# Log decays as three bf16 parts: TensorE's decay products from fp32 to accumulated bf16

### What does this kernel compute?

```python
g = -jnp.exp(dn_a_log) * jax.nn.softplus(dn_a + dn_dt_bias)     # log decay, [B,T,4]
...
G = jnp.cumsum(gc, axis=-1)                                      # within a chunk
diff = G[..., :, None] - G[..., None, :]
decay = jnp.where(causal, jnp.exp(jnp.where(causal, diff, 0.0)), 0.0)
...
rhs = jnp.concatenate([vc * bc[..., None], k_beta * jnp.exp(G)[..., None]], axis=-1)
...
S = S * jnp.exp(g_last)[..., None, None] + jnp.einsum("bhid,bhie->bhde", k_dec, v_new)
```

### What does the change do?

POOL now splits `g4` into three bf16 tiles, `gh[:, 0..2]`, each the rounding of what the ones before it leave (five more POOL instructions per chunk, each waiting for the one before; `g_ready` is set by the last). TensorE's products take the three parts one after the other into the same accumulation, with a bf16 copy of the mask, made once. The four fp32 decay products of a chunk become twelve bf16 ones, the two fp32 products of `CUM` six.

```diff
+        gh = sb("gh", [128, 3, 4], BF16)
+        mask_bf = sb("mask_bf", [128, 128], BF16)
...
+            e.tensor_copy(out=mask_bf[:], in_=maskLE[:])
...
+            def split_g(m):
+
+                e.wait_ge(S["g_part"], 5 * m + 1)
+                e.tensor_copy(out=gh[:, 0], in_=g4[:]).then_inc(S["g_part"], 1)
+                e.wait_ge(S["g_part"], 5 * m + 2)
+                tt(g4[:], g4[:], gh[:, 0], ALU.subtract).then_inc(S["g_part"], 1)
+                e.wait_ge(S["g_part"], 5 * m + 3)
+                e.tensor_copy(out=gh[:, 1], in_=g4[:]).then_inc(S["g_part"], 1)
+                e.wait_ge(S["g_part"], 5 * m + 4)
+                tt(g4[:], g4[:], gh[:, 1], ALU.subtract).then_inc(S["g_part"], 1)
+                e.wait_ge(S["g_part"], 5 * m + 5)
+                e.tensor_copy(out=gh[:, 2], in_=g4[:]).then_inc(S["g_ready"], 1)
...
-                    tt(g4[:], sp8[:, 4:8], nA[:, layer(m), :], ALU.mult).then_inc(S["g_ready"], 1)
+                    tt(g4[:], sp8[:, 4:8], nA[:, layer(m), :], ALU.mult).then_inc(S["g_part"], 1)
                     e.wait_ge(S["lnk_ready"], m + 1)
                     tt(neglbr[:], sp8[:, 0:4], lnk[:], ALU.add).then_inc(S["neglbr_ready"], 1)
+                    split_g(m)
...
                     for h in range(4):
-                        ins = mm(P[:, h * 128:(h + 1) * 128], g4[:, h:h + 1].broadcast_to([128, 128]), maskLE[:],
-                                 start=False, stop=(h == 3))
+                        for i in range(3):
+                            ins = mm(P[:, h * 128:(h + 1) * 128], gh[:, i, h:h + 1].broadcast_to([128, 128]), mask_bf[:],
+                                     start=False, stop=(h == 3 and i == 2))
...
-                    mm(bank[:, 0:4], maskLE[:], g4[:])
-                    mm(bank[:, 4:8], ones_f[:].broadcast_to([128, 128]), g4[:]).then_inc(a_sem("CUM", it, "filled"), 1)
+                    for i in range(3):
+                        mm(bank[:, 0:4], mask_bf[:], gh[:, i], start=(i == 0), stop=(i == 2))
+                    for i in range(3):
+                        ins = mm(bank[:, 4:8], ones_bf[:].broadcast_to([128, 128]), gh[:, i], start=(i == 0), stop=(i == 2))
+                    ins.then_inc(a_sem("CUM", it, "filled"), 1)
```

More of the change, by code:

```diff
@@ L31 @@
     "halo_set", "halo_kept", "dgw_ready",
-    "sq_ready", "e8_ready", "sp_ready", "lnk_ready", "g_ready", "neglbr_ready", "cc_ready", "E_ready",
+    "sq_ready", "e8_ready", "sp_ready", "lnk_ready", "g_ready", "g_part", "neglbr_ready", "cc_ready", "E_ready",
     "et_filled", "et_ready", "ets_ready", "o1_filled", "z_filled", "z_ready", "kk_filled", "qk_filled", "tr_filled",
```

### Where does the old version spend its time?

One profiled execution on the slowest core, in us unless ns is written; L12 is line 12 of the kernel. 1 busy time (PEld: TensorE's weight loads), 2 busy tenths in 40 slices (PEclk: granted clock), 3 DMA queues, 4 the chain that ended last, 5 costly groups with the idle time before them and its releaser, 6 DMA issues.

```text
span 1230.2 us, 50392 instructions; the slowest of 8 cores (1212.3 to 1230.2 us)
## 1 busy us (share of the span) xinstructions
PE 1111.0 (90%) x19824; PEld 814.6 (66%) x19824; DVE 682.2 (55%) x1546; ACT 668.0 (54%) x1909; POOL 557.7 (45%) x875
## 2 busy tenths in 40 slices
PE   3679999999999999988989999999999999999873
PEld 2567676767777776666757777677777767676441
DVE  0124555566665646655555655646666565656554
ACT  1336555556655565555545655566465655555542
POOL 9534354445544444543535544454545345444222
PEclk9789999999999999989989999999999999999886
DMA  9996011111011111167154121111111011111100
GB/s 123 153 167 89 11 45 46 39 44 46 11 46 45 45 46 40 43 79 113 45 89 95 25 67 45 45 45 45 38 35 39 19 37 37 36 37 37 37 37 35
DMA packets 38292, 66.32 MB, mean 54 GB/s; under 512 B 6800, under 2 KB 25264, under 8 KB 38064
## 3 DMA queue, kind: packets, MB, share of 16 engines
q0 software_dynamic: 27552, 27.38, 16.8%
q1 hardware_dynamic: 10512, 35.72, 8.1%
HBM read 73.69 MB, written 16.78 MB: 74 GB/s over the span
## 4 chain that ended last, share of the span: by engine, by line
PE 60%; DVE 13%; issue 11%; ACT 10%; POOL 3%; DMA 2%; DVEq 0%; ACTq 0%; POOLq 0%
PE A L518 39%; PE I L518 12%; DMA w<-w_in 2%; PE P L518 2%; DVE V L1025 2%; DVE og L1028 2%; PE RO L518 2%; ACT L866 2%; ACT og L866 1%; PE A L853 1%; ACT ET L866 1%; DVE gB L1135 1%; PE TB L812 1%; DVE S L1028 1%; PE RA L518 1%
## 5 line engine op out<-in xcount | busy, mean ns | idle before, releaser
L518 PE MATMUL A<-xT,w 128*128 128x256 bf16 (+1 forms) x2176 | 278.8, 277 | 20.6 <-DMA w<-w_in 12.2
L518 PEld LDWEIGHTS A<-xT,w 128*128 128x128 bf16 (+1 forms) x2176 | 201.0, 99 | 58.0 <-issue 29.6
L518 PE MATMUL A<-w,xT 128*128 128x512 bf16 (+1 forms) x1024 | 197.6, 331 | 5.1 <-POOL w L336 3.7
L288 POOL TENSOR_TENSOR dgw<-ident,convw 128x1024 fp32r<-128x1024 f32 x96 | 182.0, 1895 | 0.0
L518 PEld LDWEIGHTS A<-w,xT 128*128 128x128 bf16 x1024 | 80.8, 98 | 80.6 <-issue 11.3
L518 PE MATMUL A<-raw,dgw 128*128 128x256 f32 x768 | 117.4, 296 | 12.6 <-issue 7.3
L518 PE MATMUL A<-w,oT 128*128 128x512 bf16 x512 | 125.3, 389 | 3.4 <-ACT oT L866 2.4
L518 PE MATMUL I<-V 32*32 32x32 f32 (+1 forms) x7168 | 102.3, 203 | 26.0 <-DVE V L1025 14.3
L518 PEld LDWEIGHTS I<-V 32*32 32x32 f32 x7168 | 87.8, 108 | 46.8 <-issue 41.3
L518 PEld LDWEIGHTS A<-raw,dgw 128*128 128x128 f32 x768 | 100.1, 194 | 19.5 <-issue 18.0
L1028 DVE SCALAR_TENSOR_TENSOR xr<-xr,A 128x512 f32<-128x512 f32 x64 | 44.0, 688 | 110.4 <-PE A L518 110.4
(11 more groups left out here) (179 smaller groups left out, 2392.2 us busy)
## 6 DMA issues: line engine op xcount, KB each, us to landing
xr<-x SPq DMA_DIRECT2D x32, 512.0 KB, 3.8
w<-w_in POOLq DMA_DIRECT2D x14, 1024.0 KB, 24.0
xa<-x POOLq DMA_DIRECT2D x32, 256.0 KB, 4.1
x<-xr SPq DMA_DIRECT2D x16, 512.0 KB, 2.8
y<-xr SPq DMA_DIRECT2D x16, 512.0 KB, 2.6
w<-w_out POOLq DMA_DIRECT2D x4, 1024.0 KB, 39.1
lng<-ln_g SPq DMA_DIRECT2D x2, 512.0 KB, 8.6
lnb<-ln_b SPq DMA_DIRECT2D x2, 512.0 KB, 11.1
```

The source lines that it names most:

```text
L288: return e.tensor_tensor(out=out, in0=in0, in1=in1, op=op)
L518: return e.matmul(out, lhsT=lhsT, rhs=rhs, start=start, stop=stop)
```

### What were the times without the change?

| | |
|---|---|
| time, median of 3 runs | 1226.88 us (1226.58 to 1227.98) |
| profiled execution | 1231.72 us; span of its slowest core 1230.2 us |
| spans of the eight cores | 1212.3 to 1230.2 us |
| TensorE matmul (PE) | 1111.0 us busy, 90% |
| TensorE weight load (PEld) | 814.6 us, 66% |
| VectorE (DVE) | 682.2 us, 55% |
| ScalarE (ACT) | 668.0 us, 54% |
| GpSimd (POOL) | 557.7 us, 45% |
| chain that ended last | PE 60%, DVE 13%, issue 11%, ACT 10%, POOL 3%, DMA 2% |

### What was expected?

TensorE was taken to bound most of the span: 0.23 us saved at P in about 19 of 32 chunks, 4.4 us, less about 1 us for later waits, gave 1223.5 us, 8 times in 10 between 1218 and 1231 us.

### Did it help?

New time over old: 1.0234, so slower.

The change made the kernel slower: 1256.16 us (median of 4 runs, 1254.91 to 1258.27) against 1227.43 us, a ratio of 1.0234 with a 95% interval of 1.0214 to 1.0254, about 28.7 us. The profiled execution took 1255.1 us; the eight cores' spans are 1246.2 to 1253.6 us, against 1212.3 to 1230.2 us before, so every core is slower, and the mean granted clock is the same (0.972 to 0.978, against 0.967 to 0.982).

What follows compares the result with a forecast made beforehand.

Steps and rivals of the forecast that it cites:

- The split costs POOL some 2 us a chunk and the sums still find their decays.: On POOL, five dependent steps of about 0.34 us bring decays about 2 us later; 2.9 us of slack before CUM holds that.
- POOL has idle time behind it.: On POOL behind the split: idle time there was counted on after the decays come about 2 us later; no separate cost given.
- The decay products save 0.23 us a chunk, of which the end sees about 3.4 us in all.: TensorE's products into P: 0.89 to 0.66 us, on the chain in about 19 of 32 chunks, 4.4 us less about 1 us.
- The running sums' saving is lost in the wait for ScalarE's BO copy.: TensorE's six CUM products: some 0.2 us shorter, but the projection behind already waits 0.20 us for ScalarE, so counted as nothing.
- The other side of the forecast: POOL's split at 0.65 us a step: decays 0.7 us after CUM's turn, TensorE stalls, some 1235 us; chance of slower 0.17.

### Why was the prediction wrong?

The forecast was 1223.5 us, 3.4 us faster, from four steps; the measured time was 1256.2 us, 28.7 us slower.

**The main cause of the outcome** is a collision between two engines that the prediction did not look for. The split delays everything behind it on POOL by about 1.5 us (from the start of `g4` to that of the first `dgw` it is mostly 2.42 us, 0.91 us before). The product that makes the convolution weights, `dgw`, 1.9 us long, then runs while VectorE starts four subtractions of each chunk, `V<-idc,U`, both of whose inputs lie in SBUF. In the changed kernel the first of them took 1.55 us in odd iterations and 0.82 us in even ones, in place of 0.27 us, ending 0.14 us after `dgw`; over the span the group cost 66.6 us in place of 37.4 us. TensorE then waited 22.5 us in all (0.8 us before) for `ein`, which VectorE makes behind the subtractions. With POOL delayed alone, by five small steps that nobody needs, and the fp32 products kept, the kernel took 1254.1 us against 1228.7 us. Keeping the whole change and moving `dgw` past VectorE's subtractions and scan brought the ratio from 1.0234 to 1.0049, and the iterations back to the 33.3 and 37.1 us of before.

**The split costs POOL some 2 us a chunk and the sums still find their decays.** Right as far as it went: in an iteration at the change of layer the last part was ready 1.8 us behind `g4`, and the sums started 3.0 us behind that. No wait of TensorE for it shows up among the listed ones.

**"POOL has idle time behind it."** This is the step that failed. Idle time on the delayed engine was counted as slack, but the instruction that the delay moves was not placed against the other engines. In the profile of before, the last `dgw` ahead of the subtractions ended 0.09 us before they began in odd iterations and 0.82 us before in even ones: that was the slack, and the delay of 1.5 us is longer than either. The form of the warning was there too: one of the 128 subtractions of the kernel before, with a `dgw` beside it, took 1.76 us where the median was 0.28 us.

The Trainium skill's page "SBUF — State Buffer", section "Who interferes with whom", says that "A DVE instruction with two SBUF inputs contends with a GpSimd instruction that reads SBUF". The traces here agree: the subtractions and, when `dgw` was held behind the subtractions alone, VectorE's scan of the gates behind them, with two inputs in SBUF, were held until `dgw` ended (1.55 us in place of 0.27 us, 2.78 us in place of 1.22 us), and products with one input in PSUM that ran beside a `dgw` kept their 0.68 us.

**The decay products save 0.23 us a chunk, of which the end sees about 3.4 us in all.** This step failed too, by a few us. The products at P are shorter (listed 0.83 us in place of 1.05 us) and the steady iterations gained nothing from it: with the bf16 products and no split they were 33.30 and 37.11 us, against 33.34 and 37.11 us. The next product, into RO, needs `wT` from ScalarE, and in the kernel before it already began 0.14 us after the end of `wT` in 24 of 28 chunks, as it does after. From the first decay product to RO it is 1.03 us in both kernels. In the changed kernel the listed waits for `wT` are 27, 6.1 us in all, mostly 0.20 us each: what P saves. The 0.89 us from which the saving was priced comes from the iteration at the change of layer; in most others it is 1.03 us. That P's line held 2% of the chain was read as proof that a shorter P ends sooner; what else the next product waits for was not looked for.

**The running sums' saving is lost in the wait for ScalarE's BO copy.** Right: that wait of the projection rose from 5.9 to 14.8 us over 30 iterations, 0.3 us each.

**The other side of the forecast** named a slow split that stalls TensorE at the running sums, at some 1235 us. The delay was indeed what hurt, but not by that way and not by so little.

What stays open: 0.4 to 0.5% (ratio 1.0037, 1.0017 to 1.0056, with the bf16 products but no split; 1.0049, 1.0013 to 1.0085, with the whole change and `dgw` moved past subtractions and scan). The steady iterations of both are as long as before. In the traces of the five kernels with bf16 products the third chunk's gates come at 107.1 to 109.2 us (means of the eight cores), in the two with fp32 products at 105.1 and 104.7 us, so most of this loss seems to arise at the start; single cores differ by several us there, it is one execution each, and no run isolated the cause.

### What carries over to other kernels?

Work put on an engine with idle time moves everything behind it, and the question is what those moved instructions will run beside. Before adding to POOL, list its long instructions, see what VectorE does just before and after each, and count the gap between them as the slack, with VectorE's instructions whose two inputs both lie in SBUF first. Count it in every kind of iteration: here it was 0.09 us in one kind and 0.82 us in the other. And for a saving on the critical engine, find the other inputs of the next instruction: if one arrives no earlier than the saved work ended, the saving is worth nothing.

### What did the runs show of the hardware that was not expected?

A VectorE instruction with two SBUF inputs that started beside POOL's 1.9 us product `dgw` did not slow down in proportion; it stood until that product ended. The subtraction of 0.27 us took 0.75 to 1.74 us in 29 chunks, always ending 0.14 us after `dgw`, and the scan of 1.22 us took up to 2.78 us, ending 1.08 us after it. Both kinds that met it were held, and the reverse happened too: a copy of 0.19 us on POOL that began during the held scan took 1.12 us and ended with it. Shifts of 1.5 us decided whether it happened: moved out of the way of the subtractions, the same `dgw` hit the scan, and some 23 of the 28.7 us came back only when it was past both.

Twelve bf16 products whose stationary operand is one column repeated 128 times ran no slower than ones with a plain stationary operand: 217 to 219 ns listed for each, against 219 ns for `RA<-vp,TT`, a bf16 product of 128 x 128 with a plain one in the kernel before.
